# A decode layer on eight cores: memory rows on a second DMA queue, slab 0 in two pieces, the rows of ln0 over other buffers, and a new order of the steps

## The edit

- The memory rows move from SyncE's queue to ScalarE's, as two DMAs issued before anything else there: k-tiles 0 and 1 (256 KB), then k-tiles 2 to 7 (768 KB). The identity follows them.
- Slab 0 comes in two DMAs, one quarter and three quarters; slab 1 in two halves; slabs 2 and 3 whole. The splits keep their pieces and wait for the DMA that holds them. `x_own` goes after slab 1.
- The rows of ln0 get places of their own in time: `W0` over the decayed queries and keys, `B0` over the two state tiles. They are loaded after the `kv` store, `x0_rows` runs on VectorE just behind `split` 14, and the sample state is loaded on GpSimd's queue behind it.
- `kv` comes ahead of `hi`; `AFTER`, `MOVED`, `LATE_AT`, `MORE_FROM`, `WARM_UP` (5 to 6) and `FILLERS[2]` (15 to 21) change.

```diff
-    chunks = [("memK", 2), ("memV", 2), ("sq", 2), ("hi", 2), ("kv", 1), ("hq", 2), ("mq", 2), ("hg", 2),
+    chunks = [("memK", 2), ("memV", 2), ("sq", 2), ("kv", 1), ("hi", 2), ("hq", 2), ("mq", 2), ("hg", 2),
-MORE_FROM = [12, 21, 22, 34]
-WARM_UP = 5
+MORE_FROM = [12, 21, 22, 38]
+WARM_UP = 6
-LATE_AT = [12, 9, 8, 10]
-FILLERS = [0, 0, 15, 6]
-OWN_AFTER = 0
+LATE_AT = [9, 11, 8]
+FILLERS = [0, 0, 21, 6]
+OWN_AFTER = 1
 AFTER = {
-    "memK": [[("std", 4, 5), ("stats", "own"), ("inv", 4, 5), ("norm", "own")], [("ev", "memK"), ("stats", 0),
+    "memK": [[("ev", "memK"), ("std", 4, 5), ("stats", "own"), ("inv", 4, 5), ("norm", "own")], [("stats", 0),
               ("stats", 1)]],
-    "memV": [[("filler", 3), ("inv", 0, 2), ("std", 0, 2), ("xT", "own")], []],
-    "sq": [[("norm", 0)], [("ev", "memV"), ("ev", "sq")]],
-    "hi": [[("stats", 2), ("xT", 0), ("ev", "kv")], [("turn", "sq"), ("norm", 1)]],
-    "kv": [[("stats", 3), ("kv_prev",), ("ev", "hi"), ("pre_v", 0), ("inv", 2, 4), ("std", 2, 4),
-            ("turn", "kv"), ("norm", 2)]],
-    "hq": [[("xT", 1), ("ev", "hq"), ("sw_scores",)], [("xT", 2), ("pre_v", 1)]],
+    "memV": [[("inv", 0, 2), ("xT", "own"), ("filler", 3), ("norm", 0), ("std", 0, 2)], []],
+    "sq": [[], [("stats", 2), ("ev", "sq"), ("ev", "memV")]],
+    "kv": [[("xT", 0), ("std", 2, 4), ("ev", "kv"), ("norm", 1), ("turn", "sq"), ("stats", 3), ("inv", 2, 4)]],
+    "hi": [[], [("kv_prev",), ("pre_v", 0), ("turn", "kv"), ("xT", 1), ("norm", 2), ("ev", "hi")]],
+    "hq": [[("ev", "hq"), ("sw_scores",)], [("sw_norm",), ("xT", 2), ("pre_v", 1)]],
...
-    "hf": [[], [("ev", "hf"), ("turn", "hf"), ("x0_rows",)]],
+    "hf": [[("mx_values",)], [("ev", "hg"), ("pre_f", 0), ("ev", "hf"), ("turn", "hf")]],
...
-    "up_mx0": [[("pre_state", 2), ("pairs", 5), ("ev", "up_sw1"), ("level", 6), ("ev", "up_mx0")]],
-    "up_mx1": [[("pairs", 6), ("pre_state", 3)]],
-    "gate_hg0": [[("ev", "up_mx1"), ("hg_out",), ("turn_keys",), ("hg_norm",)], []],
-    "gate_hg1": [[("turn_hg",)], [("ev", "gate_hg1"), ("root", 1), ("ev", "gate_hg0")]],
-    "up_hg0": [[("filler", 1), ("ev", "up_hg0")]],
+    "up_mx0": [[]],
+    "up_mx1": [[("pairs", 6), ("ev", "up_sw1"), ("pre_state", 2), ("ev", "up_mx0"), ("pre_state", 3),
+                ("ev", "up_mx1")]],
+    "gate_hg0": [[("hg_out",), ("turn_keys",), ("level", 6)], [("hg_norm",)]],
+    "gate_hg1": [[("turn_hg",)], [("root", 1)]],
+    "up_hg0": [[("ev", "gate_hg0"), ("ev", "up_hg0")]],
-    "o": [[("mix", 1), ("new_states",)], [], [("ev", "o0"), ("ev", "o1")], [("ev", "o2"), ("filler", 2),
-           ("ln1",), ("rest", 40), ("ln1_end",)]],
+    "o": [[("mix", 1), ("new_states",)], [("ev", "o0")], [], [("ev", "o1"), ("filler", 1), ("ev", "gate_hg1"),
+           ("ev", "o2"), ("filler", 2), ("ln1",), ("rest", 40), ("ln1_end",)]],
...
+LOADS = {0: [0, 1, 4], 1: [0, 2, 4]}
+MEM_LOADS = [0, 2, 8]
 MOVED = {
     "act": {
         ("split", 32): ("split", 31),
         ("ev", "gate_hg1"): ("split", 35),
-        ("hid", 10): ("root", 2),
-        ("split", 27): ("pre_f", 3),
-        ("turn_hg",): ("split", 34),
-        ("split", 28): ("pre_k", 3),
-        ("hid", 2): ("mm", "ff4", 0),
-        ("ev", "gate_hg0"): ("rest", 35),
+        ("split", 28): ("pre_g", 3),
+        ("split", 27): ("ev", "gate_mx0"),
     "dve": {
-        ("rest", 63): ("ev", "ff10"),
-        ("hid", 8): ("rest", 63),
-        ("rest", 13): ("norm", 3),
-        ("hg_norm",): ("rest", 32),
+        ("x0_rows",): ("split", 14),
...
+        W0 = sb("ln0_w_rows", [T, D], F32, eq0)
+        B0 = sb("ln0_b_rows", [T, D], F32, sp0)
...
@block.sync
-                for p in range(PARTS.get(u, 0)):
-
-                    if u < 2:
-                        m = p + 4 * u
-                        ks = MEM_PARTS[m]
-                        sp.dma_start(MTR[:, ks[0]:ks[-1] + 1, :].rearrange("p k m -> p (k m)"),
-                                     a["mem_T"][:, MEM * ks[0]:MEM * ks[-1] + MEM]).then_inc(mem_in[m], 16)
...
+                ends = LOADS.get(u, [0, 4])
+                for p in range(len(ends) - 1):
+                    c = slice(512 * ends[p], 512 * ends[p + 1])
+                    event = raw_in[SLOT[u]] if p == len(ends) - 2 else part_in[u, p]
+                    sp.dma_start(raw[:, c], a["weights"][u][:, c]).then_inc(event, 16)
@block.gpsimd
+                    load("rows0_in", W0[:], a["ln0_w"].unsqueeze(0).to_broadcast([T, D]))
+                    load("rows0_in", B0[:], a["ln0_b"].unsqueeze(0).to_broadcast([T, D]))
...
-                elif what == "mx_values":
-
-                    full(pool, "mx_values")
-                    load("rows0_in", ROWW[0:T, :], a["ln0_w"].unsqueeze(0).to_broadcast([T, D]))
-                    load("rows0_in", ROWB[0:T, :], a["ln0_b"].unsqueeze(0).to_broadcast([T, D]))
                 elif what == "pre_f" and rest[0] == 0:
                     pool.memset(AS[:], 0.0).then_inc(S["pairs_zero"], 1)
+                    pool.wait_ge(S["x0_rows"], 1)
+                    load("state_in", SS[:], a["state_in"].rearrange("h d e -> d h e"))
@block.scalar
+            for i in range(2):
+                k0, k1 = MEM_LOADS[i:i + 2]
+                act.dma_start(MTR[:, k0:k1, :].rearrange("p k m -> p (k m)"),
+                              a["mem_T"][:, MEM * k0:MEM * k1]).then_inc(mem_in[i], 16)
+            act.dma_start(IDENT[:], a["c_ident"]).then_inc(S["ident_in"], 16)
             act.wait_ge(S["warm"], 1)
             act.activation(FIRST[:], SP[:, 0, 0:1], ACT.Tanh)
-            act.dma_start(IDENT[:], a["c_ident"]).then_inc(S["ident_in"], 16)
```

More of the change, by code:

```diff
@@ L86 @@
-    "hg": [[("mx_scores",), ("sw_values",)], [("mx_norm",), ("pre_v", 3)]],
-    "gate_sw0": [[("mx_probs",)], [("ev", "gate_sw0"), ("filler", 0), ("ev", "hg"), ("mx_values",)]],
-    "hf": [[], [("ev", "hf"), ("turn", "hf"), ("x0_rows",)]],
[L89 to L92, removed]
@@ L101 @@
-    "gate_hg1": [[("turn_hg",)], [("ev", "gate_hg1"), ("root", 1), ("ev", "gate_hg0")]],
-    "up_hg0": [[("filler", 1), ("ev", "up_hg0")]],
+    "memV": [[("inv", 0, 2), ("xT", "own"), ("filler", 3), ("norm", 0), ("std", 0, 2)], []],
[5 rows of a table added]
+    "hg": [[("mx_scores",)], [("x0_rows",), ("mx_norm",), ("sw_values",), ("pre_v", 3)]],
+    "gate_sw0": [[("mx_probs",)], []],
+    "hf": [[("mx_values",)], [("ev", "hg"), ("pre_f", 0), ("ev", "hf"), ("turn", "hf")]],
+    "gate_sw1": [[("pre_g", 0), ("pairs", 0), ("ev", "gate_sw0")], [("level", 0), ("pre_f", 1), ("filler", 0)]],
@@ new lines @@
+    "gate_mx0": [[("pairs", 1), ("pre_k", 0), ("pre_g", 1)], [("pre_f", 2), ("pre_k", 1), ("pairs", 2),
+                  ("ev", "gate_sw1"), ("pre_g", 2), ("level", 1), ("level", 2)]],
+    "gate_mx1": [[], [("level", 3), ("pre_f", 3), ("ev", "gate_mx1"), ("ev", "gate_mx0"), ("pre_state", 0),
+                  ("pre_k", 2)]],
+    "up_sw0": [[("pre_g", 3), ("pre_state", 1), ("pairs", 3), ("level", 4), ("pairs", 4), ("pre_k", 3),
+                ("root", 0), ("ev", "up_sw0")]],
+    "up_sw1": [[("pairs", 5), ("level", 5)]],
@@ L116 @@
     "ff10": [[], [("ev", "ff10"), ("hid", 9)]],
-    "out": [[("hid", 10), ("root", 2)], [], [], [], [], [], [("ev", "out0")], [], [], [("ev", "out1")], [
+    "out": [[("root", 2), ("hid", 10)], [], [], [], [], [], [("ev", "out0")], [], [], [("ev", "out1")], [
              ("ev", "out2")]],
@@ L384, in build_layer @@
         VP += [sb(f"hg_prev_v{2 + i}", [P, 512], F32, xs0 + 2048 * i) for i in range(2)]
+        eq0 = place["at"]
         EQ = [sb(f"decayed_q{i}", [P, 4, T]) for i in range(2)]
         EK = [sb(f"decayed_k{i}", [P, 4, T]) for i in range(2)]
+        W0 = sb("ln0_w_rows", [T, D], F32, eq0)
+        assert eq0 + 4096 <= place["at"]
         AS = sb("pairs", [T, 4, T])
@@ L406, in build_layer @@
         PKT = [sb(f"prev_k_rows{i}", [P, 4, P], F32, roww0 + 4096 + 2048 * i) for i in range(2)]
+        sp0 = place["at"]
         SP = sb("state_prev", [P, 4, P])
         SS = sb("state_sample", [P, 4, P])
+        B0 = sb("ln0_b_rows", [T, D], F32, sp0)
         F = sb("decay_in", [P, 4, T])
@@ L459, in build_layer @@
         raw_in = [sem(f"raw_in{i}") for i in range(NRAW + len(MORE_FROM))]
-        part_in = {(u, p): sem(f"part_in{u}_{p}") for u, n in PARTS.items() for p in range(n - 1)}
+        part_in = {(u, p): sem(f"part_in{u}_{p}") for u, n in LOADS.items() for p in range(len(n) - 2)}
         bank_full = [sem(f"bank_full{i}") for i in range(8)]
@@ L474, in build_layer @@
         x_ready = {t: sem(f"x_ready_{t}") for t in ["own", *range(len(PREV))]}
-        mem_in = [sem(f"mem_in{i}") for i in range(len(MEM_PARTS))]
+        mem_in = [sem(f"mem_in{i}") for i in range(2)]
         prev_in = [sem(f"prev_in{t}") for t in range(len(PREV))]
@@ L507, in raw_ready @@
         def raw_ready(eng, u, p=None):
-            if p is None or p == PARTS[u] - 1:
+            quarter = 3 if p is None else (4 * p + 4) // PARTS[u] - 1
```

(14 more changed lines are left out.)

11 lines of the change are left out of this document (removed), and 1 row of the table AFTER.

## The computation

```python
xp = layer_norm(x_prompt, ln0_w, ln0_b)                 # also xs from x_sample
mkv = mem_prompt @ w_mem_kv                             # memory keys and values, 256 rows
proj = x @ w_in                                         # split into sq, sk, sv, hq, hf, hi, hg, mq, gl
o_sw = window_attention(...)                            # 8 heads, window 128
f = lb + (1 - lb) * sigmoid(hf)                         # HGRN2: S_t = diag(f_t) S_{t-1} + k_t v_t^T
o_h, s_fin = hgrn2_chunkwise(silu(hq), 1 - f, hi, log(f), s0)
o_m = memory_attention(mq, mem_k, mem_v)
mix = g_sw * (o_sw @ w_up_sw) + g_hg * (o_h @ w_up_hg) + g_mx * (o_m @ w_up_mx)
h = layer_norm(ALPHA * x + mix @ w_o, ln1_w, ln1_b)
y = layer_norm(ALPHA * h + (silu(ff_gate) * ff_up) @ w_ffn_out, ln2_w, ln2_b)
```

## Where the time went without the edit

| | us |
|---|---|
| three timed runs | 331.16, 333.1, 342.86; median 333.1 |
| the profiled execution, whole | 332.41 |
| its span on the slowest core (core 4) | 330.6 |
| spans of the eight cores | 326.9 (core 3) to 330.6 (core 4) |
| TensorE busy in the span | 306.7 |
| VectorE, ScalarE, GpSimd busy | 249.1, 204.4, 32.3 |
| moved by DMA | 84.03 MB, mean 254 GB/s |

### Profiler output for the unedited kernel

How to read it: one execution, slowest core, us unless ns; L and a number is a source line. 1 busy time by engine, 2 the same in 40 slices (tenths; PEclk the granted TensorE clock), 3 DMA queues, 4 the chain that set the end, 5 groups by cost and what they waited for, 6 DMA issues and landing times.

```text
span 330.6 us, 4409 instructions; the slowest of 8 cores (326.9 to 330.6 us)
## 1 busy us (share of the span) xinstructions
PE 306.7 (93%) x1674; PEld 221.9 (67%) x1674; DVE 249.1 (75%) x279; ACT 204.4 (62%) x262; POOL 32.3 (10%) x56
## 2 busy tenths in 40 slices
PE   7759979998999999999999999898899999999991
PEld 2758846976684685888787656687566666666891
DVE  1446879197484677199686979899999999999955
ACT  2435789467966764345658658371968586789600
POOL 3000001100001013306308100011000000000000
PEclk9779999999999999999999999999999999999998
DMA  5999999585153549967299999978999999999301
GB/s 79 231 274 344 311 336 312 172 328 208 30 226 127 207 175 246 326 263 255 91 332 319 322 277 320 329 271 293 262 315 327 345 349 345 340 353 342 149 0 36
DMA packets 15561, 84.03 MB, mean 254 GB/s; under 512 B 1967, under 2 KB 3613, under 8 KB 6836
## 3 DMA queue, kind: packets, MB, share of 16 engines
q1 hardware_dynamic: 14356, 81.05, 73.8%
q0 software_dynamic: 1040, 2.64, 3.0%
q10 hardware_dynamic: 144, 0.07, 0.1%
HBM read 82.72 MB, written 1.15 MB: 254 GB/s over the span
## 4 chain that ended last, share of the span: by engine, by line
PE 77%; DMA 7%; SPq 6%; ACT 4%; DVE 4%; issue 2%; DVEq 0%; ACTq 0%
PE bank L559 22%; PE bank L561 22%; PE bank L560 22%; DMA w_raw<-in_weights 7%; SPq L940 4%; ACT w_hi L1057 2%; DVE w_lo L1356 1%; PE bank L863 1%; PE bank L751 1%; PE bank L651 1%; SPq L948 1%; PE bank L672 1%; ACT prev_x L1111 1%; SPq L936 1%; PE bank L893 1%
## 5 line engine op out<-in xcount | busy, mean ns | idle before, releaser
L1356 DVE TENSOR_TENSOR w_lo<-w_raw,w_hi 128x2048 fp32r<-128x2048 f32 (+2 forms) x78 | 164.6, 2130 | 40.4 <-ACT w_hi L1057 39.4
L1057 ACT ACTIVATE w_hi<-w_raw 128x2048 fp32r<-128x2048 f32 (+2 forms) x78 | 137.1, 1782 | 30.0 <-DMA w_raw<-in_weights 15.0
L559 PE MATMUL bank<-w_hi,own_lo 128*72 128x512 f32 (+1 forms) x104 | 41.0, 394 | 2.5 <-DVE own_lo L1396 1.4
L561 PE MATMUL bank<-w_hi,own_hi 128*72 128x512 f32 (+1 forms) x104 | 40.1, 386 | 0.0
L560 PE MATMUL bank<-w_lo,own_hi 128*72 128x512 f32 (+1 forms) x104 | 39.9, 384 | 0.0
L559 PE MATMUL bank<-w_hi,h_lo 128*72 128x512 f32 x88 | 35.1, 399 | 1.8 <-issue 1.6
L561 PE MATMUL bank<-w_hi,h_hi 128*72 128x512 f32 x88 | 34.7, 394 | 0.0
L560 PE MATMUL bank<-w_lo,h_hi 128*72 128x512 f32 x88 | 34.7, 394 | 0.0
L559 PEld LDWEIGHTS bank<-w_hi,own_lo 128*72 128x72 f32 x104 | 14.7, 141 | 10.7 <-issue 3.4
L559 PE MATMUL bank<-w_hi,hidden_lo 128*72 128x256 f32 (+1 forms) x66 | 21.0, 319 | 0.0
L561 PE MATMUL bank<-w_hi,hidden_hi 128*72 128x256 f32 (+1 forms) x66 | 21.0, 318 | 0.0
(11 more groups left out here) (296 smaller groups left out, 554.9 us busy)
## 6 DMA issues: line engine op xcount, KB each, us to landing
w_raw<-in_weights SPq DMA_DIRECT2D x68, 1024.0 KB, 8.5
w_raw<-in_weights SPq DMA_DIRECT2D x6, 512.0 KB, 13.4
prev_rows<-in_x_prev SPq DMA_DIRECT2D x3, 512.0 KB, 14.2
w_raw<-in_weights SPq DMA_DIRECT2D x4, 256.0 KB, 8.5
ln_w_rows<-in_ln_w POOLq DMA_DIRECT2D x3, 288.0 KB, 10.2
ln_b_rows<-in_ln_b POOLq DMA_DIRECT2D x3, 288.0 KB, 12.6
mem_raw<-in_mem_T SPq DMA_DIRECT2D x4, 128.0 KB, 7.3
mem_raw<-in_mem_T SPq DMA_DIRECT2D x2, 256.0 KB, 9.4
```

The lines of the kernel that those rows point to most:

```text
L559: pe.matmul(out, al, bh, start=start, stop=False, skip_group_check=True)
L561: return pe.matmul(out, ah, bh, start=False, stop=stop, skip_group_check=True)
L1057: return act.activation(dst, src, ACT.Copy)
L1356: dve.tensor_tensor(WL[SLOT[u]][:, k, :], RAW[SLOT[u]][:, k, :], f32(WH[HI[u]][:, k, :]), ALU.subtract).then_inc(w_lo, 1)
```

## Timing with the edit

The edit hardly moved the run time (-0.43%).

| | kernel before | changed kernel |
|---|---|---|
| time, median of 12 and 12 runs, us | 332.62 | 331.33 |
| ratio of times, 95% interval | | 0.9957 (0.9939 to 0.9976) |
| the same ratio, timed again with the experiments | | 0.9937 (0.9905 to 0.9968) |
| profiled execution: time, span of the slowest core, us | 332.4, 330.6 (core 4) | 331.1, 329.2 (core 5) |
| profiled execution: mean over the eight spans, us | 328.7 | 327.0 |

A forecast was written before the change was run, and what follows sets the result against it. TensorE, busy 306.7 of 330.6 us, was taken as the bound, its head waiting for slab 4 behind full DMA engines. -1.7 - 2.1 + 0.6 + 1.3 = -1.9 took 332.4 to 330.5 us; range 329.0 to 331.9, whole 326.5 to 334.5.

The forecast's parts named there:

- head: Start to the second slab of `sq`: slab 4 lands 2.0 us earlier, 0.3 is lost again; -1.7 us.
- later waits: TensorE's waits before 79.27, 128.73 and 189.22 go, by reordered work; -2.1 us together.
- ScalarE's order: At 195 to 215 us, `turn_hg` ahead of split 34 delays the chain over `mix` 0 and `mix` 1; +0.6 us.
- fillers: At ln1, 12 more filler instructions delay the transposes of the normed rows; +1.3 us.
- the rate: Head: longer rows raise 243 GB/s in 10 to 16 us towards 334; 1.5 us taken of 0 to 2.3.
- the issue: Head: first weights issued at about 0.74 us instead of 1.21, no longer behind a memory piece; -0.5 us.
- the start: Head, 4 to 8 us: a second queue might fill the low rate, worth up to 2.6 us; taken as 0.
- rival B: Second queue also fills the start, slab 4 comes 5.4 us earlier, head -5.1: 327.1 us; chance 0.13.
- Rival A: Second queue brings only the earlier issue, row size nothing; head -0.5 + 0.3: 332.0 us; chance 0.20.
- The 0.68 and the 0.51: TensorE's waits before 128.73 (`turn` hf) and 189.22 (last `pairs`), to be covered by other work; -0.7 and -0.5 us.
- The 0.91: TensorE's wait before 79.27 for a bank freed in `sw_scores`, to go as `xT` 1 moves ahead; -0.9 us.
- rival C: Slower: ScalarE's order delays `mix` 0 by 2.5, fillers add 1.3, three later waits return: 334.5 us; chance 0.12.

The follow-up runs named there:

- e6: Kernel before with only the new loads of the head (two queues, large pieces, `x_own` after slab 1): ratio 0.9933 to the kernel before, mean span 326.6 us.
- e11: Changed kernel with the old loads of the head (one queue, small pieces, `x_own` after slab 0): ratio 1.0010 to the kernel before, mean span 329.3 us.
- e3: Changed kernel with `turn_hg` behind split 34 and `gate_hg0`'s copy behind rest 35, as before: ratio 0.9882 to the kernel before, mean span 325.5 us.
- e1: Changed kernel with 15 fillers at ln1 instead of 21: ratio 0.9917 to the kernel before, mean span 325.4 us.
- e5: Changed kernel with both queues but the small pieces of before for weights and memory rows: ratio 1.0039 to the kernel before, mean span 328.5 us.
- e4: Changed kernel with its large memory pieces issued on SyncE's queue, so one queue: ratio 0.9968 to the kernel before, mean span 326.8 us.
- e2: Changed kernel with the cached keys and values issued after slab 9 instead of 11: ratio 0.9927 to the kernel before, mean span 326.8 us.

## Review

### Why the prediction was right, and where a step of it was not

**The time.** 330.5 was forecast, -1.9 on the profiled execution; -1.4 and -2.1 came by the ratios and -1.8 in the mean span. The four terms, on the mean over the cores:

| term | forecast | measured | by |
|---|---|---|---|
| head | -1.7 | -2.4 | balance; loads alone -2.1 (e6), -2.5 (e11) |
| later waits | -2.1 | -2.0 | balance |
| ScalarE's order | +0.6 | +1.3 | balance, e3 |
| fillers | +1.3 | +1.3 | balance, e1 (1.4) |

Two terms were mis-sized in opposite senses, by 0.7 each, so the sum is better than its steps, and that is luck.

**The head.** The mechanism was right in the main. The whole gain stands at the landing of slab 4, as forecast: its split begins 2.5 us earlier in the mean and the second slab of `sq` 2.4. The sum was 1.5 for the rate, 0.5 for the issue and 0 for the start. Larger pieces carry most of it: 1.7 of the 2.5 with two queues (e5), and 2.4 with one, `x_own`'s place included (e11 against e4). That 243 GB/s in 10 to 16 was the rate of small rows doesn't hold, though: small pieces moved 282 to 312 in that window in e11 and e5, and only over the first 24 us are they slower. The issue, 0.5 in the forecast, didn't show: with one queue, where the weights are again issued second, the mean span is the same (e4), to within some 0.4. The start does fill up in part (138 to 208 GB/s in 4 to 8), a sign that I had given to rival B, but as e4 shows it isn't worth time: "I take 0" was right beside large pieces, by an argument that was half right. What I didn't see is the interplay: once there are two queues it is the memory rows, the smaller transfer, whose cutting costs most, and little of that by the rate. On core 4, slab 4's split was at 31.7 and the second slab of `sq` at 41.5, far ahead of the 36 and 46.3 that I had given as signs; most of that is one core's luck, for the slowest core went from 48.01 to 44.62 and the mean by 2.4. From there to the end core 4 took 284.6 us and not the 282 of the forecast; 1.6 of that is the half clock, which it had in this execution and not in that of the kernel before. In the mean the stretch went from 283.4 to 284.1, where the three later terms together gave -0.2.

**Rival A** (the second queue brings only its earlier issue, and nothing comes from row size) fails by its second half, by the 1.7 us of e5 and the 2.4 between e11 and e4. Its own sign, the GB/s in 10 to 16, can't decide it, as e5 shows. Its first half stands beside large pieces; beside small ones up to 0.8 us may be the queue's. The sentence that I cited for it, of the Trainium skill, "DMA: Bandwidth & Descriptors", section "Issuing engines are not separate DMA queues", holds beside large pieces: e4 and the changed kernel have the same mean span. My error would have been to read from it that the whole change of the loads could bring nothing.

**Later waits.** The 0.68 and the 0.51 of the earlier trace rows are gone. The 0.91 isn't: it is 0.65 now, or is hidden by a wait for `cache_v`, whose move to after slab 11 I didn't price at all (it costs nothing, e2). So of 2.1 only 1.5 comes from where I said, and yet the stretch is 2.0 shorter. The other 0.5 isn't located: the profile shows no other idle time of TensorE behind `win_probs`, before or after.

**ScalarE's order** is the step that failed, forecast at +0.6 and measured at +1.3. It was followed as a delay of the chain over `mix` 0 and `mix` 1 ("split 34 ends at 202.1 ... +0.6"), and that wait stayed at 1.14. The delay came out earlier: `up_hg0` needs the bank of `gate_hg0`, and TensorE waits 1.12 us for it. Its price was between my ends (0 to +2.5), but I had looked for the wrong consumer. The mechanism of rival C, ScalarE's order passing through whole, was thus nearer for this term; its other condition, the three waits coming back, wasn't met, and its +2.5 was too much.

**ln1** came as worked out, to a tenth, though two waits changed on the way: the 0.33 before the second pair of normed rows went, and the one before ff0 grew from 0.20 to 0.74. The sign "no wait on normed rows" was met.

**Also priced at nothing:** `x0_rows`, `MORE_FROM`, `kv` ahead of `hi`, the warm-up. No wait of TensorE in the balance points to any of them. They weren't tried one by one, apart from the warm-up; e11 shows that together with the new order they are worth no gain. The +0.3 for `inv` before `xT` own wasn't isolated. From slab 4's split to the second slab of `sq` it is 10.0 us before and 10.1 changed (9.9 in the second execution), which speaks against it.

### What to carry to other kernels

A second DMA queue on engines that are already full brought at most 0.8 us here, and nothing beside large pieces. Larger pieces brought 1.7 to 2.4. If two queues feed one product, the one whose piece is waited for shouldn't be the one with the short rows: cutting only that side cost 1.3 us. A rate read in one window of one core, or even of all eight, can point the wrong way; read when the transfer that is waited for lands. A step that an engine could do while it waits belongs ahead of the wait: two lines of ScalarE's order were worth as much as half of the new loads. And a wait that a change adds isn't a cost until it is seen on all cores: read the stretch around it, since it may only stand where another wait stood.
